# The last mixer's banded attention moved in between the matmuls of its own projection

**Profiler page.** How to read it: one execution, slowest core, us unless ns; L and a number is a source line. 1 busy time by engine, 2 the same in 40 slices (tenths; PEclk the granted TensorE clock), 3 DMA queues, 4 the chain that set the end, 5 groups by cost and what they waited for, 6 DMA issues and landing times. The chain is left out here.

```text
span 3544.9 us, 42501 instructions
## 1 busy us (share of the span) xinstructions
PE 3282.9 (93%) x17466; PEld 2587.6 (73%) x17466; DVE 1572.7 (44%) x2407; ACT 1178.2 (33%) x1908; POOL 116.3 (3%) x148
## 2 busy tenths in 40 slices
PE   7898899999999899999998999989999968899998
PEld 5555577888888656788877677878886746778886
DVE  2144545434345245555454443343334447343344
ACT  2134423223233244433334433332222415332232
POOL 0012200000000022000000100000000000000000
PEclk9999999999999999999997999989999978799999
DMA  6500014333212200223321111122221210122231
GB/s 245 215 1 1 1 48 149 133 123 107 61 61 75 88 1 1 71 96 96 95 96 50 43 37 42 54 74 97 97 96 60 79 50 1 66 84 95 95 95 60
DMA packets 74031, 269.28 MB, mean 76 GB/s; under 512 B 9064, under 2 KB 9832, under 8 KB 72560
## 3 DMA queue, kind: packets, MB, share of 16 engines
q1 hardware_dynamic: 73840, 266.57, 22.2%
HBM read 264.44 MB, written 2.10 MB: 75 GB/s over the span
## 5 line engine op out<-in xcount | busy, mean ns | idle before, releaser
L420 PE MATMUL PS<-room,WHI 128*128 128x512 f32 (+1 forms) x7200 | 2045.9, 381 | 50.5 <-DVE room L704 13.8
L420 PEld LDWEIGHTS PS<-room,WHI 128*128 128x128 f32 x7200 | 1272.0, 191 | 340.3 <-issue 92.5
L420 PE MATMUL PS<-room,WLO 128*128 128x512 f32 (+1 forms) x3600 | 1241.8, 375 | 0.0
L420 PEld LDWEIGHTS PS<-room,WLO 128*128 128x128 f32 x3600 | 640.3, 191 | 129.3
L376 DVE TENSOR_TENSOR WLO<-RING,WHI 128x1024 fp32r<-128x1024 f32 x371 | 453.2, 1222 | 420.4 <-ACT WHI L367 419.5
L367 ACT ACTIVATE WHI<-RING 128x1024 fp32r<-128x1024 f32 x371 | 390.2, 1054 | 546.7 <-PE PS L420 526.7
L826 DVE SCALAR_TENSOR_TENSOR H<-PS,VEC,H 128x511 f32<-128x511 f32 (+1 forms) x132 | 83.1, 657 | 309.4 <-ACT H L804 309.4
L804 ACT ACTIVATE H<-PS,VEC 128x512 f32<-128x512 f32 (+1 forms) x132 | 88.4, 703 | 350.9 <-PE PS L420 350.9
L1257 PE MATMUL PS<-room 96*128 96x256 f32 (+1 forms) x432 | 154.3, 476 | 11.2 <-ACT SQ L1368 7.7
L763 DVE SCALAR_TENSOR_TENSOR X<-PS,MOD,X 128x512 f32<-128x512 f32 x96 | 60.5, 658 | 220.6 <-PE PS L420 220.6
L1463 DVE TENSOR_REDUCE room<-PS 128x1 f32<-128x768 f32 (+1 forms) x120 | 101.9, 849 | 100.8 <-PE PS L1257 100.3
(11 more groups left out here) (349 smaller groups left out, 2763.9 us busy)
## 6 DMA issues: line engine op xcount, KB each, us to landing
RING<-in_stream SPq DMA_DIRECT2D x370, 512.0 KB, 3.5
room<-in_w_ada SPq DMA_DIRECT2D x84, 512.0 KB, 5.6
H<-in_w_ada SPq DMA_DIRECT2D x12, 512.0 KB, 4.5
room<-in_consts SPq DMA_DIRECT2D x4, 1024.0 KB, 9.1
room<-in_wq SPq DMA_DIRECT2D x2, 1728.0 KB, 6.8
X<-in_x_in SPq DMA_DIRECT2D x2, 1536.0 KB, 10.6
room<-in_wple SPq DMA_DIRECT2D x2, 1024.0 KB, 4.8
out_dram<-H SPq DMA_DIRECT2D x8, 256.0 KB, 2.0
```

The costliest lines, as they stand in the source:

```text
L420: mm = pe.matmul(acc, wt[:, w], xt[:, k * xw + lo:k * xw + lo + q], start=(k == 0 and z == 0), stop=(k == kt - 1 and z == 2))
```

**Timings so far.**

| what | value |
|---|---|
| median of three runs | 3548.94 us |
| the profiled execution, its span | 3546.62 us, 3544.9 us |
| granted TensorE clock, mean of the span | 0.952 |
| TensorE (PE) busy | 3282.9 us, 93% |
| VectorE (DVE) busy | 1572.7 us, 44% |
| ScalarE (ACT) busy | 1178.2 us, 33% |
| GpSimd (POOL) busy | 116.3 us, 3% |
| the last mixer's projection | 2801 to 2869.4 us |
| its tables, V and rotation | 2869.4 to 2911.8 us |
| its 16 heads | 2911.8 to 3028 us |
| its output product | 3028 to 3077 us |

**Reference program.**

```python
def mixer_c(hn, pos, w_qkv, b_qkv, sinks, w_o, b_o):      # 16 query heads, 4 key/value heads, head 64, window 128
    proj = (hn @ w_qkv + b_qkv).astype(F32)               # 512 x 1536: 1024 of q, 256 of k, 256 of v
    q = rope(proj[..., :C_Q].reshape(b, s, C_HEADS, C_HD), pos)
    k = rope(proj[..., C_Q:C_Q + C_KV].reshape(b, s, C_KV_HEADS, C_HD), pos)
    v = proj[..., C_Q + C_KV:].reshape(b, s, C_KV_HEADS, C_HD)
    ...
    def block(args):                                      # 4 blocks of 128 queries, 256 keys each
        j, qj = args
        kj = lax.dynamic_slice_in_dim(kp, j * WINDOW, 2 * WINDOW, axis=1)
        vj = lax.dynamic_slice_in_dim(vp, j * WINDOW, 2 * WINDOW, axis=1)
        valid = band & (j * WINDOW - WINDOW + s_idx >= 0)
        sc = jnp.where(valid, jnp.einsum('btkgd,bskd->bkgts', qj, kj) * scale, -jnp.inf)
        m = jnp.maximum(jnp.max(sc, -1), sink)
        pr = jnp.exp(sc - m[..., None])
        den = jnp.sum(pr, -1) + jnp.exp(sink - m)
        return jnp.einsum('bkgts,bskd->btkgd', pr / den[..., None], vj)
    o = jnp.moveaxis(lax.map(block, (jnp.arange(nb), q)), 0, 1).reshape(b, s, C_Q)
    return o @ w_o + b_o

# around it, in the layer:
h = h + rmsnorm(mixer_c(rmsnorm(h, gains[0]), ...), gains[1])
h = h + rmsnorm(jnp.square(jax.nn.relu(rmsnorm(h, gains[2]) @ w_up)) @ w_down, gains[3])
h = h + jax.nn.sigmoid(h @ w_ple_gate) * (p @ w_ple)
```

**Patch.** The phases after the projection are gone. `chain_c` writes one program per engine for rotation, V, tables and heads, as a generator that stops at given steps, and `linear` gives each such program eight steps a unit, so that its instructions stand between the projection's matmuls. K and V units are projected first. Two heads that share a tile now go together: their score and value matmuls alternate between partitions 0 to 63 and 64 to 127, and one bank takes the values of both. GpSimd takes the cosine product and the division by the sum, which VectorE did. The outputs are written from PSUM straight into a high part (ScalarE) and a low part (VectorE), where `mix_out` reads them. The steps, also those of the first layer's mixer, are taken two at a time after every second block, and where there are 512 tokens bank 7 is free once the square root has read it.

```diff
@@ -430,16 +403,16 @@
                 products(j, k)
             if weave is not None:
                 weave(pe, k)
-            if tick is not None:
-                tick(pe)
+            if tick is not None and k % 2:
+                tick(pe, 2)
         for j in range(group, count):
             if fill is not None:
                 fill(pe, j)
             begin(j)
             for k in range(kt):
                 products(j, k)
-                if tick is not None:
-                    tick(pe)
+                if tick is not None and k % 2:
+                    tick(pe, 2)
 
     def turns(eng, take, split, then):
         if before is not None:
@@ -638,7 +611,8 @@
             out = c.bank(6, P, t * P) if t < 4 else c.bank(7, P, (t - 4) * P)
             mm = pe.matmul(out, c.RC[:, 8 + t:9 + t].broadcast_to([P, P]), c.ID[:], start=True, stop=True)
         mm.then_inc(*spread.up())
-        c.bank_free[6] = c.bank_free[7] = [over]
+        c.bank_free[6] = [over]
+        c.bank_free[7] = [over] if nt > 4 else [sqrt.at(1)]
 
...
+C_UNITS = (8, 9, 10, 11) + tuple(range(8))
...
+class Steps:
+
+
+    def __init__(self, c, **programs):
+        self.engines = {"pe": c.nc.tensor, "act": c.nc.scalar, "dve": c.nc.vector}
+        self.programs = programs
+        self.clock = dict.fromkeys(programs, 0)
+        self.going = {}
+
+    def until(self, name, tick):
+        while self.clock[name] < tick:
+            yield
+
+    def advance(self, name, eng):
+        if name not in self.going:
+            self.going[name] = self.programs[name](eng)
+        more = next(self.going[name], "ended") != "ended"
+        self.clock[name] += 1
+        return more
+
+    def tick(self, eng, n=1):
+        name = [e for e in self.programs if self.engines[e] is eng][0]
+        for _ in range(n):
+            self.advance(name, eng)
...
+    def scalar(act, j, acc):
+        u = C_UNITS[j]
+        act.activation(c.a(place_c(u), NL), acc[0][0], ACT.Identity, bias=c.vec("b_qkv", u)).then_inc(*put.up())
+
...
+    def swap(pe, i):
+        own(pe, (2,), sined.at(i + 1))
+        pe.wait_ge(*put.at(i + 1 if i < 2 else i + 3))
+        if i == 0:
+            pe.wait_ge(*loaded.at(3))
+        pe.matmul(c.bank(2), partner, place(i), start=True, stop=True).then_inc(*swapped.up())
+
+    def turn(pe, a):
+        pe.wait_ge(*normed.at(a + 1))
+        own(pe, (6,), pt_a.at(a + 1))
+        own(pe, (7,), pt_v.at(a + 1))
+        for j in range(8):
+            mm = pe.transpose(c.bank(6 + j // 4, P, (j % 4) * P), s(a, j * P, P), c.ID[:])
+        mm.then_inc(*turned.up())
+
+    def pe_chain(pe):
+        for i in range(2):
+            yield from steps.until("pe", 10 + 2 * i)
+            swap(pe, i)
+        for i in range(2):
+            yield from steps.until("pe", 18 + 8 * i)
+            own(pe, (3,), v_put.at(i + 1))
+            pe.wait_ge(*put.at(3 + i))
+            for t in range(4):
+                mm = pe.transpose(c.bank(3, P, t * P), c.a(o["VT"] + i * NL + t * P, P), c.ID[:])
+            mm.then_inc(*v_turned.up())
+        for t in range(10):
+            begin = 33 + 8 * t
+            yield from steps.until("pe", begin)
+            if t < 8:
+                swap(pe, 2 + t)
+            if 1 <= t <= 8:
+                yield from steps.until("pe", begin + 1)
+                turn(pe, 2 * t - 1)
+            if t < 8:
+                yield from steps.until("pe", begin + 2)
+                own(pe, (2, 3), masked.at(2 * t + 1))
+                own(pe, (4, 5), masked.at(2 * t + 2))
+                pe.wait_ge(*roped.at(3 + t))
                 for j in range(4):
...
+                    for r in range(2):
+                        q = (64 * r, 64 * r + 64)
+                        mm = pe.matmul(c.bank(2 + 2 * r + j // 2, 256, (j % 2) * 256), c.a(o["Q"] + t * NL + j * P, P, *q),
+                                       c.a(o["K"] + (t // 4) * (NL + P) + j * P, 2 * WIN, *q), start=True, stop=True)
+                mm.then_inc(*scores.up())
+            if 1 <= t <= 8:
+                yield from steps.until("pe", begin + 3)
+                own(pe, (6,), low.at(t))
+                pe.wait_ge(*pt_a.at(2 * t))
+                pe.wait_ge(*pt_v.at(2 * t))
+                if t == 1:
+                    pe.wait_ge(*v_put.at(2))
+                    pe.wait_ge(*cleared.at(3))
                 for j in range(4):
                     for z in range(2):
...
+                        for r in range(2):
+                            kv = 2 * ((t - 1) // 4) + r
+                            mm = pe.matmul(c.bank(6, P, j * P, 64 * r, 64 * r + 64), c.a(o["V"] + (j + z) * 256 + kv * 64, 64),
+                                           pt(r, (2 * j + z) * P, P), start=(z == 0), stop=(z == 1))
+                mm.then_inc(*values.up())
+            if t < 8:
+                yield from steps.until("pe", begin + 7)
+                turn(pe, 2 * t)
+
+    def exp(act, a):
+        act.wait_ge(*neg.at(a + 1))
+        act.activation(col(SINK, a), col(NEG, a), ACT.Exp, bias=c.vec("sink", sink_of[a])).then_inc(*sink.up())
+        for j in range(4):
+            ins = act.activation(s(a, j * 256, 256), s(a, j * 256, 256), ACT.Exp, bias=col(NEG, a, j, 1), accum_out=col(SUM, a, j, 1))
+        ins.then_inc(*probs.up())
+
+    def copy_a(act, a):
+        act.wait_ge(*turned.at(a + 1))
+        if a >= 2:
+            act.wait_ge(*values.at(a // 2))
+        act.activation(pt(a, 0, NL), c.bank(6), ACT.Copy).then_inc(*pt_a.up())
+
+    def act_chain(act):
+        act.wait_ge(*angle.at(10))
+        act.activation(sin, tmp(1), ACT.Sin).then_inc(*wave.up())
+        act.activation(cos, s(0, NL, NL), ACT.Sin).then_inc(*wave.up())
+        for t in range(10):
+            begin = 33 + 8 * t
+            if 1 <= t <= 8:
+                yield from steps.until("act", begin + 1)
+                copy_a(act, 2 * t - 1)
+            if t < 8:
+                yield from steps.until("act", begin + 4)
+                exp(act, 2 * t)
+            if 1 <= t <= 8:
+                act.wait_ge(*values.at(t))
+                act.activation(xh[:, (t - 1) * NL:t * NL], c.bank(6), ACT.Copy).then_inc(*high.up())
+            if t < 8:
+                yield from steps.until("act", begin + 5)
+                exp(act, 2 * t + 1)
+                yield from steps.until("act", begin + 7)
+                copy_a(act, 2 * t)
...
+    def rope(dve, i):
+        dve.wait_ge(*swapped.at(i + 1))
+        if i == 0:
+            dve.wait_ge(*tables.at(1))
+        if i >= 2:
+            dve.wait_ge(*roped.at(i - 1))
+        dve.tensor_tensor(tmp(i), c.bank(2), sin, ALU.mult).then_inc(*sined.up())
+        dve.wait_ge(*sined.at(i + 1))
+        dve.wait_ge(*cosined.at(i + 1))
+        dve.tensor_tensor(place(i), place(i), tmp(i), ALU.add).then_inc(*roped.up())
+
+    def mask(dve, a):
+        dve.wait_ge(*scores.at(a // 2 + 1))
+        if a == 0:
+            dve.wait_ge(*wave.at(2))
+        if a >= 4:
+            dve.wait_ge(*turned.at(a - 3))
+        b = 2 + 2 * (a % 2)
+        dve.scalar_tensor_tensor(s(a), c.PS[:, 512 * b:512 * b + NK], scale, c.a(o["MASK"], NK), ALU.mult, ALU.add).then_inc(*masked.up())
+        dve.wait_ge(*masked.at(a + 1))
+        dve.tensor_reduce(col(MAX, a), s(a).rearrange("p (j k) -> p j k", j=4), AX, ALU.max).then_inc(*top.up())
+        dve.wait_ge(*top.at(a + 1))
+        dve.tensor_scalar(col(NEG, a), col(MAX, a), c.vec("sink", sink_of[a]), -1.0, ALU.max, ALU.mult).then_inc(*neg.up())
...
+    def divide(dve, a):
+        dve.wait_ge(*probs.at(a + 1))
+        dve.wait_ge(*sink.at(a + 1))
+        dve.tensor_tensor(col(SUM, a), col(SUM, a), col(SINK, a), ALU.add).then_inc(*summed.up())
+        dve.wait_ge(*summed.at(a + 1))
+        dve.reciprocal(col(REC, a), col(SUM, a)).then_inc(*rec.up())
...
+    def copy_v(dve, a):
+        dve.wait_ge(*turned.at(a + 1))
+        if a >= 2:
+            dve.wait_ge(*values.at(a // 2))
+        dve.tensor_copy(pt(a, NL, NL), c.bank(7)).then_inc(*pt_v.up())
...
+        dve.wait_ge(*wave.at(2))
+        dve.tensor_scalar(sin, sin, c.vec("sign"), None, ALU.mult).then_inc(*tables.up())
+        dve.wait_ge(*tables.at(1))
+        for i in range(2):
+            yield from steps.until("dve", 10 + 2 * i)
+            rope(dve, i)
+        for i in range(2):
+            yield from steps.until("dve", 18 + 8 * i)
+            dve.wait_ge(*v_turned.at(i + 1))
+            dve.tensor_copy(c.a(o["V"], 5 * 256).rearrange("p (t w) -> p t w", w=256)[:, 1:5, i * P:i * P + P],
+                            c.bank(3).rearrange("p (t w) -> p t w", w=P)).then_inc(*v_put.up())
+        for t in range(10):
+            begin = 33 + 8 * t
+            yield from steps.until("dve", begin)
+            if t < 8:
+                rope(dve, 2 + t)
+            if 1 <= t <= 8:
+                yield from steps.until("dve", begin + 1)
+                copy_v(dve, 2 * t - 1)
+            if t < 8:
```

(177 more changed lines are left out.)

52 lines of the change are left out of this document (removed).

**Outcome.** Faster: a run takes 1.3% less time than it did.

The changed kernel takes 3499.21 us (median of four runs, 3498.59 to 3506.97) against 3547.62 us, a ratio of 0.9871 with a 95% interval of 0.9853 to 0.9888: 48 us, 1.3%, faster. The profiled execution took 3498.59 us, its span is 3496.8 us.

The account below looks back on a forecast made before the run. TensorE bounds the projection; serial phases after it leave it idle. Units 28, K rotation and V 2, pairs 116, end 6: 152 for 227 us, gain 75; output product 3 more, 5 off: 3476 us, range 3448 to 3508.

Parts of the forecast that it names:

- TensorE bounds the projection, not what follows: Last mixer: TensorE busy 68.38 of 68.40 us in the projection; 52 of 227 us idle, all on the path.
- A pair of heads is one in-order loop of 14.5 us: Heads of the last mixer: scores, mask, maximum, exponentials, division, transposes in one loop; eight pairs take 116 us.
- the price of the division: GpSimd's division in a pair's loop: about 1.5 us, by 819 ns for 768 columns.
- the other terms of the loop: Pair's loop: first transposes start about 8 us after the scores; the rest, through scores of two heads, about 6.5 us.
- a lower clock or a slower GpSimd: Allowance against the gain: 5 us for a lower clock or GpSimd slower beside VectorE.
- Two heads' matmuls overlap in part: Pair's loop: matmuls of the two halves overlap in part; alone a head's values took 1.96 and scores 1.99 us.
- Five units of projection and the K rotation, 30 us, then the first scores: Start of the last mixer: five projection units 28 us, K rotation and V 2 us, tables hidden behind the projection.
- Splitting early gives 3 us in the output product: Output product after the heads: splitting the outputs early gives about 3 us more.
- The coarser steps and bank 7 are worth about nothing: Steps taken by two and the earlier release of bank 7: worth about nothing.

**Why the time fell by 48 us, and what the forecast had wrong.**

The forecast was 3476 us with a range of 3448 to 3508, a gain of 72 us, nearly all of it in the last mixer. The kernel takes 3499.21 us, inside the range, but the sum had two errors that partly cancel: the mixer with its output product gained 27 us and not 73, and something priced at nothing gained 16 us. That the time lies inside the range is luck: without those 16 us and 5 us of scatter it would be about 3520 us (an estimate), above the range.

**The main cause.** The rewritten mixer gains because its attention now stands between the matmuls of its projection: with the same code all placed after the projection the kernel takes 3537.54 us instead of 3499.21 us, and the mixer's stretch, from one norm's root to the next, is 289.4 us instead of 255.4 us (282.6 us before the change). So the overlap is worth 34 us, and the rest of the rewrite, with the division on GpSimd in it, costs the mixer 7 us. Pairs of heads, direct output and the missing barriers were not priced one by one. What the overlap brings is limited by GpSimd's division: TensorE waits 45.4 us for it in the mixer, and with the division on VectorE the kernel takes 3459.45 us and the mixer's stretch 219.2 us. The other third of the gain is the earlier release of bank 7: put alone into the kernel before it gives 3528.05 us for 3546.46 us (the kernel before, measured beside it).

**"TensorE bounds the projection, not what follows."** Right. Before, the 227 us from the projection's first matmul to the output product had 52 us of idle TensorE, and the changed kernel puts projection matmuls into such waits. But the sum of idle time did not fall: it is 53 us of 203, as 45.4 us of waiting for GpSimd are new, and what fell is the busy time, 175 to 150 us.

**"A pair of heads is one in-order loop of 14.5 us."** The mechanism was right, scores to mask to exponential to division to transposes and back, but the period is 20.3 us in the middle of the sweep. The step that failed is the price of the division, put at about 1.5 us a head on the ground of 819 ns for 768 columns (scaled by columns, four times 256 are 1.1 us): it takes 4.71 us. Three things are in it. That mean mixed two shapes, of 905 ns (768 columns) and 478 ns (256 columns), so that four instructions of 256 columns had to be 1.9 us even in that form. Without a second operation the same instruction takes 924 instead of 483 ns (medians of two kernels that differ in nothing else), which no row of the kernel before showed; that makes 3.6 us. And in six of the eight pairs the fourth instruction took 1.95 to 2.00 us, 1.1 us more, beside a pass of VectorE that makes the low part of a weight unit; in the last two pairs, with no unit left to split, all four took 0.93 us at most. With the division at 1.14 us on VectorE the period is 14.65 us, within 1% of the forecast; the other terms of the loop were sized well: from the end of a pair's scores to the first transposes it is 7.8 us for the 8 forecast, and from there to the end of the next scores 6.9 us for 6.5. In the changed kernel they are 11.4 and 8.7 us.

**The clock.** The forecast took 5 us off for a lower clock or a slower GpSimd. The clock costs more than that, and it comes with the wait: behind a wait of 4.97 us the granted clock is 0.50, the lower level of 1.2 GHz, and eight transposes take 1.97 us; behind a wait of 1.34 us it is 1.00, the full 2.4 GHz, and they take 1.09 us. The Trainium skill, "TensorE: Matmul & The Clock Gate", part 1, has the same two levels and has the array fall to the lower one when idle; the trace agrees. A wait in a loop is thus paid twice. Of 5.5 us that two such turns differ, 3.6 us is the division itself, and the other 1.9 us lie where TensorE works at a granted clock of 0.60 instead of 1.00. The length of the wait does not decide it alone: where VectorE divides, the eight transposes took 1.97 us at a clock of 0.50 behind a wait of 2.71 us in the seventh pair, where the last matmul of the projection lies just before it, and in a kernel whose heads' matmuls run one half of the array after the other they took 1.09 to 1.51 us behind four waits of 3.6 us and 1.97 us behind a fifth. Over six turns the clock costs some 11 us and the longer fourth division some 6 us, both estimates from these figures.

**"Two heads' matmuls overlap in part."** Right, and better than assumed: a pair's 16 score matmuls take 2.00 us in alternation, a single head's eight took 1.99 us before, and the pair's values 1.97 us for 1.96. With the halves in turn they take 2.96 and 3.33 us. The Trainium skill, "TensorEngine Tiling (Array Packing)", Key Properties, has different tiles of the array load and multiply in parallel; the runs agree. But the kernel with the halves in turn takes 3503.76 us, not to be told from 3499.21 us, since the saving falls into the wait for the division.

**"Five units of projection and the K rotation, 30 us, then the first scores."** They come 43.2 us after the projection's first matmul. The sine tables are not hidden for free: in its program ScalarE makes the sines before it takes the first unit out of its bank, and it waited 5.6 us for VectorE's angles, so TensorE stood for 3.7 us; the rotation cost another 1.5 us of waiting, the mean clock is 0.91, and 133 matmuls of the projection stand there, five and a half units and not five. Tables and rotation took 42.4 us before, so most of them is hidden, not all.

**"Splitting early gives 3 us in the output product."** Right in size: 45.1 us for 47.9 us, from its first matmul to the sums for its norm; the granted clock is 1.00 there and was 0.94. The 2.88 us for which TensorE waited ahead of it before are gone as well.

**"The coarser steps and bank 7 are worth about nothing."** Half wrong. Steps taken by two, alone in the kernel before, gave 3540.53 us, a ratio of 0.9986 (0.9975 to 0.9997), with nothing in the stretch where they act that stands out of the scatter between traces (453 to 464 us with these steps, 456 us without). Bank 7 alone gives 18 us in the median and 16.3 us in the traces: 3.9, 6.2 and 6.2 us at the three places where a norm is followed by the squares of the next norm. The forecast asked only who uses bank 7 in the linear products, and overlooked the sums of squares, for which TensorE waited 9.05 us after the root's spread; the wait is now 2.85 us. The trace of before had the wait, in its list of what TensorE waited for.

**The rest** of the difference, about 5 us, lies in stretches that the change does not touch, or touches only by the steps, above all in the first network, where kernels with that same code differ by 5 us from trace to trace (604.9 to 610.4 us between its second and third root). It is taken as scatter.

**What to carry to other kernels.**

When a chain is put between the matmuls of another product, price one turn of it on the engines that run it in order, with rows of exactly the shape and form of each instruction, and look for what the neighbouring engine does in the same stretch: work that is moved to an idle engine is still on the chain, and here the move of a division to GpSimd cost 40 us of the gain. For each buffer that a change releases earlier, list every later user of it, the small ones too. And cut the two traces at the same events before explaining a total: the total was near the forecast while two of its terms were far off.

**What the runs showed that was not expected.**

- On GpSimd, a product of 128x256 float32 with a column takes 924 ns (median) when the instruction has one operation and 483 ns when it has a second one, times 1.0; eight in a row with one operation took 8.31 us, and with two 4.70 us, each with one instruction in it that ran 1.1 us longer (next point). The Trainium skill, "GPSIMD Engine Reference", 4.1 Engine selection, puts GpSimd with one input at roughly line rate; with one operation these runs do not bear it out, since VectorE does four such instructions in 1.14 us.
- GpSimd is slower while VectorE makes the low part of a weight unit (a difference of two tensors of 128x1024 in SBUF, 1.23 us). Everywhere in four traces where the two overlap by more than 0.6 us, 27 times, GpSimd's instruction takes longer: the division takes 1.95 to 2.01 us instead of 0.92, in its form with two operations 1.45 to 1.54 us instead of 0.48, and the cosine product of 128x512 takes 1.82 to 1.89 us instead of 1.27 to 1.30. Beside VectorE's product that reads PSUM the cosine product stayed at 1.29 us. With the attention behind the projection, where no weight unit is split beside it, all 64 divisions took 917 to 926 ns. No run moved that pass alone, so this rests on the overlap in the traces.
- The two halves of the array in turn are not twice as slow as in alternation: 2.96 for 2.00 us, and 3.33 for 1.97 us.
